# Local attention with the values stationary: two heads share an output bank and are turned back together

### Which function is being tuned?

```python
def windowed_sink_gqa(q, k, v, kc, vc, sink):
    ...
    s_loc = jnp.einsum('bnqhgd,bnkhd->bhgnqk', qb, kb).astype(jnp.float32) * scale
    s_loc = jnp.where(valid, s_loc, NEG_INF)
    s_ctx = jnp.einsum('bnqhgd,bchd->bhgnqc', qb, kc).astype(jnp.float32) * scale
    ...
    p = jax.nn.softmax(jnp.concatenate([s_loc, s_ctx, s_sink], axis=-1), axis=-1).astype(v.dtype)
    nk = 3 * blk
    o = (jnp.einsum('bhgnqk,bnkhd->bnqhgd', p[..., :nk], vb)
         + jnp.einsum('bhgnqc,bchd->bnqhgd', p[..., nk:nk + C], vc))
    return o.reshape(B_, S, Hq * Dh)
```

### What does the change do?

The values become the stationary operand and the turned probabilities, 128 columns, move. The result then has the 64 value columns on the partitions and the queries along the free axis. Of two successive heads the even one is written to the lower 64 partitions and the odd one to the upper 64 of the same bank. VectorE copies the pair to SBUF, TensorE turns it back into the second 128 columns of the bank (bt), and one VectorE operation scales both heads. The hardware loop of TensorE, ScalarE and VectorE is written out round by round; SyncE keeps its loop.

```diff
--- before.py
+++ after.py
@@ -636,7 +636,8 @@
         ps_l = [st.ps(f"l{b}", [P, BANK]) for b in range(2)]
         ps_c = [st.ps(f"c{b}", [P, BANK]) for b in range(2)]
         tp = st.ps("t", [P, 2, BANK])
-        po = [st.ps(f"po{b}", [P, DA]) for b in range(2)]
+        po = [st.ps(f"po{b}", [P, BANK]) for b in range(2)]
+        o_t = [st.sb(f"o_t{b}", [P, P]) for b in range(2)]
         sink_in, sink_ok = st.sem("sink_in"), st.sem("sink_ok")
         q_in = [st.moves(f"q_in{s}", 4 if local else 1) for s in Z]
         o_out = [st.moves(f"o_out{s}") for s in Z]
@@ -644,17 +645,20 @@
 
         ready_in = {HA // 2: 1, HA + HA // 2: 0}
         order = [("s", 0)]
-        for u in range(U + 1):
-            order += ([("s", u + 1)] if u + 1 < U else []) + ([("t", u)] if u < U else []) + ([("pv", u - 1)] if u else [])
+        back = lambda u: u >= 2 and u % 2 == 1
+        for u in range(U + 2):
+            order += ([("s", u + 1)] if u + 1 < U else []) + ([("t", u)] if u < U else []) + ([("bt", u - 2)] if back(u) else []) + ([("pv", u - 1)] if 1 <= u <= U else [])
         pe = st.steps("pe", *[f"{n}{u}" for n, u in order])
         v_order = []
-        for u in range(-1, U + 1):
+        for u in range(-1, U + 2):
             if u + 1 < U:
                 v_order += [f"{n}{u + 1}" for n in (("loc",) if local else ()) + ("mx", "nm")]
             if 0 <= u < U:
                 v_order += ([f"tv{u}"] if local else []) + [f"den{u}", f"rd{u}"]
-            if u >= 1:
-                v_order += [f"o{u - 1}"]
+            if u >= 2 and u % 2 == 0:
+                v_order += [f"cp{u - 1}"]
+            if back(u):
+                v_order += [f"o{u - 2}"]
         dve = st.steps("dve", *v_order)
         a_order = ["ctx0"]
         for u in range(U):
@@ -667,10 +671,8 @@
         def each_round(engine, prologue, body):
 
             prologue(0, 0)
-            if rounds > 1:
-                with engine.Fori(0, rounds - 1) as it:
-                    body(it, True)
-            body(rounds - 1, False)
+            for it in range(rounds):
+                body(it, it < rounds - 1)
 
         def next_tile(it, u, more, make):
 
@@ -729,6 +731,7 @@
                 def body(it, more):
                     for n, u in order:
                         s, h = units[u]
+                        assert 0 <= u < U
                         b = u % 2
                         kvh = h // (HA // KVA)
                         if n == "s":
@@ -748,8 +751,12 @@
                             for j in range(nt):
                                 tr = te.transpose(tp[:, j // 4, (j % 4) * P:(j % 4 + 1) * P], pr[b][:, j * P:(j + 1) * P], ident)
                             tr.then_inc(*pe.did(f"t{u}"))
+                        elif n == "bt":
+                            te.wait_ge(*dve.now(it, f"cp{u}"))
+                            te.transpose(po[u // 2 % 2][:, P:2 * P], o_t[u // 2 % 2][:], ident).then_inc(*pe.did(f"bt{u}"))
                         else:
-                            te.wait_ge(*earlier(dve, it, "o", u - 2))
+                            if u % 2 == 0:
+                                te.wait_ge(*earlier(dve, it, "o", u - 3))
                             te.wait_ge(*act_s.now(it, f"ta{u}"))
                             if local:
                                 te.wait_ge(*dve.now(it, f"tv{u}"))
@@ -757,7 +764,7 @@
                                 vc = slice((KVA + kvh) * DA, (KVA + kvh + 1) * DA)
                                 loc_j = lo // P
                                 v = kv[:, ds(it * 2 + s + j, 1), vc].rearrange("p a n -> p (a n)") if j < loc_j else kv[:, NPAD + j - loc_j, vc]
-                                mm = te.matmul(po[b][:], pt[b][:, j * P:(j + 1) * P], v, start=j == 0, stop=j == nt - 1)
+                                mm = te.matmul(po[u // 2 % 2][b * DA:(b + 1) * DA, 0:P], v, pt[b][:, j * P:(j + 1) * P], start=j == 0, stop=j == nt - 1)
                             mm.then_inc(*pe.did(f"pv{u}"))
 
                 each_round(te, queries, body)
@@ -866,14 +873,20 @@
                             ve.reciprocal(rd[:, u:u + 1], rd[:, u:u + 1]).then_inc(*dve.did(f"rd{u}"))
 
                         next_tile(it, u + 2, more, rotate)
-                        if u:
+                        if u >= 2 and u % 2 == 0:
                             g = u - 1
+                            ve.wait_ge(*pe.now(it, f"pv{g}"))
+                            ve.tensor_copy(o_t[g // 2 % 2][:], po[g // 2 % 2][:, 0:P]).then_inc(*dve.did(f"cp{g}"))
+                        if back(u):
+                            g = u - 2
                             s, h = units[g]
                             ve.wait_ge(*dve.now(it, f"rd{g}"))
-                            if h == 0:
+                            if h == 1:
                                 ve.wait_ge(*o_out[s].before(it))
-                            ve.wait_ge(*pe.now(it, f"pv{g}"))
-                            ve.tensor_scalar(ot[s][:, h * DA:(h + 1) * DA], po[g % 2][:], rd[:, g:g + 1], None, ALU.mult).then_inc(*dve.did(f"o{g}"))
+                            ve.wait_ge(*pe.now(it, f"bt{g}"))
+                            pair = lambda t: t.rearrange("p (h n) -> p h n", h=2)
+                            ve.tensor_tensor(pair(ot[s][:, (h - 1) * DA:(h + 1) * DA]), pair(po[g // 2 % 2][:, P:2 * P]),
+                                             rd[:, g - 1:g + 1].rearrange("p (h a) -> p h a", a=1).to_broadcast([P, 2, DA]), ALU.mult).then_inc(*dve.did(f"o{g}"))
 
                 each_round(ve, first, body)
```

### What did one profiled run look like?

The page is one execution under the profiler, slowest core; times in us unless marked ns, Lnnn a source line. Parts: engine busy times, 40 slices in busy tenths (PEclk is TensorE's granted clock), DMA queues, the critical chain, the costliest instruction groups (busy, mean ns, idle before and its releaser), DMA issues. The chain is left out here.

```text
span 5102.2 us, 69516 instructions
## 1 busy us (share of the span) xinstructions
PE 3974.2 (78%) x27782; PEld 3062.5 (60%) x27782; DVE 1839.3 (36%) x2742; ACT 1298.0 (25%) x2474; POOL 844.6 (17%) x706
## 2 busy tenths in 40 slices
PE   4897999574666888887659998985559997749992
PEld 1896776474563344333648887863339996646661
DVE  2211443533314555555141114433535554411112
ACT  2111333311112333323111112323314553301111
POOL 1000000000002333233000102200025563110002
PEclk7898555576777998988869999996679998859996
DMA  7222000224210000000332213222683334449985
GB/s 265 85 76 65 17 14 15 95 74 155 74 25 15 2 2 2 4 1 25 103 127 75 67 42 104 79 77 92 166 192 77 74 90 138 161 145 360 323 285 181
DMA packets 344426, 506.37 MB, mean 99 GB/s; under 512 B 88157, under 2 KB 239838, under 8 KB 342878
## 3 DMA queue, kind: packets, MB, share of 16 engines
q1 hardware_dynamic: 336602, 477.05, 29.6%
q0 software_dynamic: 7568, 25.70, 1.3%
HBM read 369.14 MB, written 133.48 MB: 99 GB/s over the span
## 5 line engine op out<-in xcount | busy, mean ns | idle before, releaser
L1722 PE MATMUL gg_ps_p<-gg_wh,h 128*128 128x512 f32 x1280 | 396.2, 391 | 21.8 <-DVE gg_wl L1761 21.8
L506 PE MATMUL in_ps_p<-in_wh,h 128*128 128x352 f32 (+1 forms) x1536 | 351.3, 316 | 26.5 <-DVE in_wl L520 26.5
L1396 ACT ACTIVATE lq_p<-lq_ps_s 128x512 f32<-128x512 f32 x320 | 189.7, 595 | 458.9 <-PE lq_ps_s L1332 457.8
L1722 PEld LDWEIGHTS gg_ps_p<-gg_wh,h 128*128 128x128 f32 x1280 | 241.6, 189 | 72.5 <-DVE gg_wl L1761 22.2
L506 PEld LDWEIGHTS in_ps_p<-in_wh,h 128*128 128x128 f32 x1536 | 262.9, 190 | 27.3 <-issue 14.7
L3257 PE MATMUL ex_ps_g<-ex_wgu,ex_xt 128*128 128x256 f32 x1024 | 234.0, 388 | 27.3 <-DVE ex_xt L3308 14.0
L1722 PE MATMUL gg_ps_p<-gg_wl,h 128*128 128x512 f32 x640 | 249.9, 391 | 0.0
L506 PE MATMUL out_ps_p<-out_wh,m 128*128 128x256 f32 x1152 | 212.1, 287 | 40.7 <-DVE out_wl L520 40.7
L506 PE MATMUL in_ps_p<-in_wl,h 128*128 128x352 f32 (+1 forms) x768 | 241.1, 314 | 0.0
L1591 PE MATMUL cg_ps_p<-h,cg_wh 128*128 128x512 f32 x768 | 239.8, 393 | 0.5 <-ACT cg_ct L1605 0.4
L3257 PEld LDWEIGHTS ex_ps_g<-ex_wgu,ex_xt 128*128 128x128 f32 x1024 | 195.5, 193 | 60.8 <-DVE ex_xt L3308 19.6
(11 more groups left out here) (529 smaller groups left out, 8510.5 us busy)
## 6 DMA issues: line engine op xcount, KB each, us to landing
ex_wgu<-in_moe_w_gate_dram SPq DMA_DIRECT2D x32, 1024.0 KB, 8.3
ex_wgu<-in_moe_w_up_dram SPq DMA_DIRECT2D x32, 1024.0 KB, 11.0
ex_wd<-in_moe_w_down_dram SPq DMA_DIRECT2D x32, 1024.0 KB, 9.4
ada_w<-in_w_ada_dram SPq DMA_DIRECT2D x12, 2048.0 KB, 19.9
gg_w<-in_w_in_dram SPq DMA_DIRECT2D x20, 1024.0 KB, 5.1
yb<-ex_y SPq DMA_DIRECT2D x32, 512.0 KB, 6.4
p<-in_o SPq DMA_DIRECT2D x8, 1760.0 KB, 7.2
cg_w<-in_w_in_dram SPq DMA_DIRECT2D x12, 1024.0 KB, 6.9
```

The costliest lines, as they stand in the source:

```text
L506: mm = te.matmul(ps[n % NB][:, 0:cw], a, b, start=n_ == 0, stop=n_ == len(todo) - 1)
L1396: act.activation(pt[e][t % NBUF][:], ps[e][t % 2][:], ACT.Exp, scale=scale).then_inc(exp_s, 1)
L1722: mm = te.matmul(ps[n % 8][:], a, b, start=k == 0 and m == 0, stop=k == KT - 1 and m == 2)
```

### What were the times without the change?

| what | before |
|---|---|
| median of 3 runs | 5103.69 us (5102.74 to 5104.4) |
| the profiled execution's own time | 5103.83 us |
| its span | 5102.2 us |
| TensorE busy | 3974.2 us (78%) |
| VectorE busy | 1839.3 us (36%) |
| ScalarE busy | 1298.0 us (25%) |
| mean granted TensorE clock | 0.828 |

### What did the forecast say?

TensorE was taken to bound the local attention. An unchanged clock gave 5104 + 8 = 5112 us; a risen clock saved 110 us and perhaps 15 more, with the additions inside the unit. Forecast 4982 us, range 4935 to 5112.

### What happened to the run time?

The edit saved 2.2% of the run time.

The changed kernel takes 4990.92 us, the median of 4 runs (4986.92 to 4996.74), against 5103.99 us before. The ratio is 0.978, 95% interval 0.9763 to 0.9797: 113 us less, faster. The profiled execution took 4992.73 us with a span of 4991.1 us, against 5103.83 us and 5102.2 us.

A forecast was written before the change was run, and what follows sets the result against it.

The forecast's parts named there:

- Only TensorE's sum counts: Local attention: TensorE is busy 287.8 of 300 us, VectorE and ScalarE have slack, so only TensorE's work sets the time.
- A value instruction costs the same with 128 columns moving as with 64, perhaps less: Local attention value step: 0.22 us per instruction at the low clock either way; perhaps 4 us come back in total.
- The saving of 4 us in this term: Local attention value step: perhaps 4 us come back from shorter value instructions.
- The clock would rise: Local attention on TensorE: 3.5 us of unbroken 128-column work per unit lifts the granted clock from 0.50 to 1.00.
- held at 3.7 us by the chain from scores to probabilities: Local attention unit: TensorE's 5.8 us halves to 2.9, but this chain does not speed up and keeps it near 3.7 us.
- The clock would mostly stay up, in some 55 of 64 units: Local attention: the clock mostly stays at 1.00, saving about 2 us in each of some 55 units, 110 us.
- The context part would gain 15 us from the clock: Context part of the local attention: the higher clock saves perhaps 15 us more.
- The turn back costs about 12 us in all: Local attention: one turn of 0.22 us for each of 40 head pairs, 9 us, plus round-end copy waits, 3 us.

### Why was the prediction right?

The main cause of the measured outcome is TensorE's granted clock in the latent part of the attention: 0.50 (1.2 GHz) throughout before, 0.86 on average after, with stretches at 1.00 (2.4 GHz). With it that part went from 396.1 to 278.2 us, 117.9 us less, while the context part, where the clock stayed at 0.50, grew by 5.9 us. The clock rose because the ten value instructions of each unit (one head of one query block) now move 128 columns instead of 64. This was shown, not only argued: with the old layout kept and only the number of moving columns raised from 64 to 128 the kernel took 4983.25 us and the clock was 0.85; with 96 columns 5016.56 us and 0.75; with the rounds written out alone 5099.8 us and 0.50. The new layout with 64 of its 128 columns moving took 5039.63 us, at a clock of 0.56 over the stage. How the chip decides on the clock is not shown by these runs.

Point by point:

- *Only TensorE's sum counts, since VectorE and ScalarE have slack.* It held in the main. The kernel after shows the same durations on VectorE and ScalarE (the exponential 0.83 us instead of 0.82, the maximum 0.82 in both), and the time went with TensorE's clock. But at the high clock the waits for them are no longer small: TensorE was idle for 34 us of the 278 of the latent part, and for 23 of 396 before.
- *A value instruction costs the same with 128 columns moving as with 64, perhaps less, since a turn with 128 columns took the same 0.22 us.* Nearly right. At the low clock the step of ten takes 2.33 us instead of 2.16, 0.17 us more, where up to 0.06 us less was hoped for. The saving of 4 us in this term was not there. Something else was not foreseen: where no turn back stands between, the five turns ahead of the value step hold the engine 1.26 us instead of 1.12, so that a unit costs 6.02 us instead of 5.72. With the old layout and 128 columns they took 1.12 us (527.93 to 529.05), so this cost belongs to the new layout; why is open.
- *The clock would rise, since turns and values together form an unbroken stretch of 128-column work.* This was the step that carried the forecast, and the clock did rise. The evidence for it was thin. It was read from another stage, where sixteen turns in a row at the low clock (3831.16 to 3834.67 us) were followed by a granted clock of 1.00. At sixteen like turns shortly before (3811.95 to 3815.53 us) the clock was still 0.50 until after 3817 us, when other matmuls had followed. What shows the cause is the run in which only the value instructions were widened. The Trainium skill's page "TensorE: Matmul & The Clock Gate" says in Part 4 that turns in transpose mode do not count towards that clock as matmuls do; the float32 turns by an identity of that stage, 0.22 us each and with nothing between them, went against it at the second of the two places, and here the trace decides. The same page of the Trainium skill, in the section on why this matters for your kernels, advises keeping TensorE busy continuously to get the full clock. By that rule alone the kernel before should have had it, with 287.8 of 300 us busy and no idle time at all from 600 to 616 us; its granted clock was 0.50. A busy engine need not move many columns: in the old layout ten value instructions held it 2.16 us with 64 columns moving and 2.27 us with 128.
- *The unit would then be held at 3.7 us by the chain from scores to probabilities.* Mis-sized, and no row was given for the 3.7 us: a unit at the high clock takes 3.20 us, 3.09 us in the old layout with 128 columns. There the chain fits beside TensorE's work; it shows in the waits at the start of a round.
- *The clock would mostly stay up, in some 55 of 64 units, saving 2 us each, 110 us.* The saving was 117.9 us. The size came out close by luck, because two errors met: a unit shortened by 2.52 us (5.72 to 3.20), not 2, and 117.9 us is the worth of only 47 such units, not 55. A mean of 0.86 between levels of 0.50 and 1.00 puts (1.00 - 0.86) / 0.50 = 28% of the latent part, 78 us, at the low one. Six falls that follow a rest of 1.88 us, while the queries of the next block are evicted, make 20.5 us of it. The start of the stage makes 13.0 us, the starts of three later rounds 37.6, and the last microseconds before the context part the rest.
- *The context part would gain 15 us from the clock.* This was wrong. With two turns and four value instructions per unit and short waits between, the clock stayed at 0.50, and the part got 5.9 us longer: per unit the value step took 1.04 us instead of 0.88, 16 x 0.16 = 2.6 us; each of eight turns back held the engine 0.35 us, 2.8 us; and in the other eight units the turns ahead of the value step held it 0.14 us longer, 1.1 us. That is 6.5 us.
- *The turn back costs about 12 us in all.* It is of that order or below: without it the latent part was 8.6 us and the context part 2.3 us shorter in one trace of each kernel, and the median 4.4 us lower, with intervals that overlap.

The forecast was 4982 us. Its terms, 5104 - 110 - 15, give 4979 us; the other 3 us have no term. 4990.92 us was measured, 12 us over the sum of the terms. The context part accounts for 20.9 us of that (15 us of gain expected, 5.9 us of loss found), less the 7.9 us that the latent part gave over the 110 us: 13 us.

### What carries over to other kernels?

A stage in which TensorE is busy all the time may still run at half its clock, so read the granted clock of the stage before counting instructions. Here the value instructions, 64 columns moving behind a weight load of 128, were what kept it there: widening them to 128 columns in the old layout cost 0.11 us per ten at the low clock, and the kernel gained 120 us. In the new layout a unit without a turn back cost 0.30 us more at the low clock, and the kernel gained 113 us. Before a layout is turned round for that, try the cheapest way to more moving columns, here the values of both heads in one instruction with half of the result unused. It took 4983.25 us against 4990.92 us for the new layout, a difference within the overlap of the two intervals, and needed three lines.

### What did the runs show of the hardware that was not expected?

- Less work was slower. The changed kernel with half of the probability columns left out took 5039.63 us, 49 us more than with all of them: its value step fell from 2.33 to 1.26 us at the low clock, but the granted clock over the stage was 0.56.
- Between the two ends the clock is mixed and the runs spread: with 96 columns they went from 4998.93 to 5029.53 us, with the 64 columns of the kernel before from 5102.74 to 5104.4 us in one set of four runs and from 5095.62 to 5111.55 us in another of thirteen.
- A turn of 128 columns that stands alone between other work held TensorE for 0.35 us at the low clock (783.22 to 783.57 us in the kernel after), against 0.22 us within a row of turns. Where it stood, though, the turns ahead of it held the engine 0.14 us less than in the units without one (0.48 instead of 0.62 us). The timeline of the kernel after:

```profile
783.22 0.42 PE L756 MATMUL wc_ps_po<-ident,wc_o_t 128*128 128x128 f32 x1
783.57 1.12 PE L767 MATMUL wc_ps_po<-wc_pt,wa_kv 128*64 128x128 f32 x4
```
